# All-token stage of a hybrid trunk layer: the Hyena product moved from GpSimd to VectorE, the turns three tiles later, two loads earlier

## The chip, the cores and the metric

The kernel runs on the 8 cores of one Trainium2 chip. Each core has TensorE (matrix products, results in PSUM), VectorE, ScalarE and GpSimd (elementwise work) and SyncE, whose queue SP issues the DMAs. The engines run their own instruction streams in order and wait for each other through semaphores. The metric is the time on the device in microseconds of the slowest core, the median of the runs.

## The reference

One layer on 2048 latent tokens of width 1024 with 256 context tokens. A normalised `u` is projected into eleven parts. What the changed stage makes is the recurrence of branch A and the start of branch C:

```python
u = layer_norm(h) * (1.0 + scale) + shift
(a_in, a_gate, q, k, v, b_gate, c_in, c_gate, g_a, g_b, g_c) = jnp.split(u @ w_in[l], IN_SPLITS, axis=-1)
xa = dwconv_centred(a_in, lru_conv_w[l], lru_conv_b[l])          # 4 taps
ya_x, ya = rglru_bidir(xa_x, xa, ...)        # r, i = sigmoid(gates of xa); a = exp(log_a);
                                             # b = sqrt(1 - a*a) * (i * xa); h_t = a_t h_{t-1} + b_t, both ways
z = dwconv_centred(c_in, conv_w, conv_b)                         # 3 taps
x0, x1, v = jnp.split(z, 3, axis=-1)
w = x1 * v                                                       # the Hyena product
y = long_conv_bidir(w, h_fwd, h_bwd).astype(w.dtype) + d_skip * w
```

Then follow attention (branch B), the merge of the branches, an output projection and a LayerNorm. All is float32.

## The kernel before

Each core makes the outputs of its own 256 tokens, and it makes `a_in`, `x1` and `v` for all 2048 tokens itself, since the recurrence and the long convolution need every token. A float32 product is made of three TensorE products of a high and a low part (`three`, lines 172 to 174).

The program is a row of blocks. The change touches one of them, the all-token stage (lines 1094 to 1524), and in it the second half. The stage goes over 16 chunks, q = 0 to 15. Chunks 0 to 7 are 256 tokens each of `a_in` (4 tiles of 128 channels, convolved, and stored to `xc_dram`). Chunks 8 to 15 are the same tokens again with 8 tiles each: x1 and v of channel tile 0, x1 and v of channel tile 1, and so on. Beside these runs the recurrence of branch A, one channel tile t = 0 to 3 on every two chunks, so on 16 tiles, which the list of the order numbers o = 0 to 15; chunks 8, 10, 12, 14 hold o = 0 to 7 (the even chunks here) and chunks 9, 11, 13, 15 o = 8 to 15 (the odd ones).

What one tile does: TensorE makes 24 products into one of five PSUM banks `pb`; ScalarE takes the first tap into `cb`, a ring of four (line 1419); VectorE adds the other taps (line 1487, two instructions) and signals `conv_done`. After each second tile GpSimd multiplies x1 and v (line 1329) into `wx`, which holds two chunks, and signals `prd_done`. ScalarE's next taps wait for products that free their part of the ring.

What one turn does: the product of a chunk must stand token by token, so two turns per chunk transpose it on TensorE (line 1381, four transposes each, into the single bank `pw`). ScalarE copies the high part (`wsh`, line 1427), VectorE makes the low part (`wsl`, line 1494), SP stores both (lines 1249 and 1251). A turn on TensorE waits for all four products of its chunk and, because there is one bank `pw`, for the `wsl` of the turn before:

```python
pe.wait_ge(prd_done, NB * (q + 1))
after(pe, wsl_done, n)
```

What the recurrence of a channel tile t does, by o: at o = 1 to 4 the gates on TensorE (line 1373, twelve matrix products a group, on convolved tokens `xc` and weights `lw`) and their sigmoids on ScalarE; at 5 to 7 the decays (exponentials on ScalarE, lines 1500 and 1501 on VectorE) and the input products on GpSimd (line 1334, six in all); at 9 to 11 the roots (line 1506 on VectorE); at 12 the forward scan (line 1512) and at 13 the backward scan and its tail (lines 1514 to 1524) on VectorE. The convolved tokens of the next t are loaded by SP in two pieces (line 1291), once all six input products and all gates of this t are through. GpSimd also makes the low parts `ul` of the tokens of the next chunk (line 1320), at o = 0 to 3 and 8 to 11, and SP's token loads (line 1239) wait for them to free a ring of three.

All engines walk one list, `ORDER` (lines 1150 to 1191), and each takes from it what is its own, so the place of an entry in the list is its place on every engine. For one tile the list has gates, decays and inputs, roots, loads, scans, turns, the tile itself, and last the splitting of the next chunk's tokens. After tile 15 of the last chunk the two turns of that chunk follow.

Of the kernel before, what the change touches and what calls it, by code (L numbers as in the profile page):

```python
# [25 lines left out]
ALU = mybir.AluOpType  # L26
# [10 lines left out]
NB = 512 // P  # L37
# [86 lines left out]
def after(eng, sem, n):  # L124

    if n > 0:
        eng.wait_ge(sem, n)


def build_trunk(nc, a, out):  # L130
# [45 lines left out]
    with top:  # L176
# [28 lines left out]
        PIECES, ORDER = [], []  # L205
# [876 lines left out]
        with ExitStack() as cx:  # L1082
# [52 lines left out]
            def first_tile(q):  # L1135

                return NA * q if q < NCH else NA * NCH + NW * (q - NCH)
# [15 lines left out]
            for q in range(2 * NCH):  # L1153
                per = NA if q < NCH else NW
                for j in range(per):
                    if q == 0 and j + 1 < NA:
                        ORDER.append(("weights", j + 1))
                    if q in (4, 5) and j % 2 == 0:
                        ORDER.append(("weights", NA + 2 * (q - 4) + j // 2))
                    if q == NCH and j < 2:  # L1160
                        ORDER += [("weights", NW + 2 * j), ("weights", NW + 2 * j + 1)]
                    if q >= NCH:

                        t, o = divmod(NW * (q - NCH) + j, 2 * NW)
                        if 1 <= o < 1 + GATES:
                            ORDER.append(("gates", (t, o - 1)))
                        if 5 <= o < 8:
                            ORDER += [("decay", (t, o - 5)), ("input", (t, 2 * (o - 5))), ("input", (t, 2 * (o - 5) + 1))]
                        if 9 <= o < 12:
                            ORDER.append(("root", (t, o - 9)))  # L1170
                        if o in (6, 7) and t + 1 < NB:
                            ORDER.append(("load gates", (t + 1, o - 6)))
                        if 12 <= o < 14:
                            ORDER.append(("scan", (t, o - 12)))
                        if o in (11, 13) and t + 1 < NB:
                            ORDER.append(("load", (t + 1, o // 2 - 5)))
                        if j in (2, 3) and q > NCH:
                            ORDER.append(("turn", 2 * (q - NCH - 1) + j - 2))
                    if 1 <= q < 5 and j % 2:
                        ORDER.append(("gate", 2 * (q - 1) + j // 2))  # L1180
                    if q in (5, 6) and j == 1:
                        ORDER.append(("gate", q + 3))
                    ORDER.append(("tile", (q, j)))
                    if q + 1 < 2 * NCH:

                        ORDER += [("split", (q + 1, k)) for k in range(min(SPLITS[per] * j, KD), min(SPLITS[per] * (j + 1), KD))]
                    if q == NCH - 1 and j in (1, 2):
                        ORDER.append(("load", (0, j - 1)))
                    if q == 2 and j < 2:
                        ORDER.append(("load gates", (0, j)))  # L1190
# [34 lines left out]
            with nc.Block() as block:  # L1225
# [87 lines left out]
                @block.gpsimd  # L1313
                def _(pool):
                    g = nc.gpsimd
                    for what, n in ORDER:
                        if what == "split":
                            q, k = n
                            high_taken(pool, q, k)
                            g.tensor_tensor(ul[:, q % 2, k, :], slice_in(q, k), uh[:, q % 2, k, :].bitcast(F32), ALU.subtract).then_inc(ul_done, 1)  # L1320
                        elif what == "tile" and n[0] >= NCH and n[1] % 2:
                            q, j = n
                            i = first_tile(q) + j
                            pool.wait_ge(conv_done, i + 1)
                            if q == NCH:
                                pool.wait_ge(row_in[0], 96)

                            after(pool, wt_mm, 2 * (q - NCH - 1))
                            g.tensor_tensor(wx[:, q % 2, j // 2, :], cb[:, (i - 1) % 4, :], cb[:, i % 4, :], ALU.mult).then_inc(prd_done, 1)  # L1329
                        elif what == "input":  # L1330
                            t, i = n
                            pool.wait_ge(gate_read, 2 * SEGS * (t + 1))
                            at, width, first = INPUTS[i]
                            g.tensor_tensor(ig[:, at:at + width], ig[:, at:at + width], xc[:, first:first + width], ALU.mult).then_inc(ix_done, 1)
# [127 lines left out]
                def _(dve):  # L1462
                    v = nc.vector
                    st = dve_steps.on(dve)
                    for what, n in ORDER:
# [9 lines left out]
                        elif what == "tile":  # L1475

                            q, j = n
                            i = first_tile(q) + j
                            dve.wait_ge(tap_done, i + 1)
                            o = cb[:, i % 4, :]  # L1480
                            if q < NCH:
                                taps = [(k, lv[:, j, k:k + 1]) for k in (1, 2, 3)]
                            else:
                                t, c = divmod(j, 2)
                                taps = [(1 + k, hv[:, t, 3 + 3 * c + k:4 + 3 * c + k]) for k in (1, 2)]
                            for at, tap in taps:
                                ins = v.scalar_tensor_tensor(o, pb[:, i % BANKS, at:at + CO], tap, o, ALU.mult, ALU.add)  # L1487
                                if at < 3:
                                    st(ins)
                            ins.then_inc(conv_done, 1)  # L1490
                        elif what == "turn":
                            dve.wait_ge(wsh_done, n + 1)
                            after(dve, w_out[n % 2], 32 * (n // 2))
                            v.tensor_tensor(wsl[:, n % 2, :].bitcast(F32R), pw[:, :], wsh[:, n % 2, :], ALU.subtract).then_inc(wsl_done, 1)
                        elif what == "decay":

                            t, o = n
                            dve.wait_ge(a_done, PARTS * t + o + 1)
                            dve.wait_ge(row_mm, 8)
                            st(v.tensor_tensor(h[:, part(o)], rg[:, part(o)], rg[:, part(o)], ALU.mult))  # L1500
                            v.scalar_tensor_tensor(th[:, part(o)], h[:, part(o)], 1.0, th[:, part(o)], ALU.add, ALU.mult).then_inc(sq_ready, 1)
                        elif what == "root":
                            t, o = n
                            dve.wait_ge(root_done, PARTS * t + o + 1)
                            dve.wait_ge(ix_done, NIX * (t + 1))
                            st(v.tensor_tensor(ig[:, part(o)], ig[:, part(o)], th[:, part(o)], ALU.mult))
                        elif what == "scan":

                            t, backward = n
                            fw, bw = slice(0, S_ALL + L - OWN), slice(S_OF - 1, S_ALL + OWN - 1, -1)  # L1510
                            if not backward:
                                st(v.tensor_tensor_scan(th[:, fw], rg[:, fw], ig[:, fw], 0.0, ALU.mult, ALU.add))
                                continue
                            st(v.tensor_tensor_scan(h[:, bw], rg[:, bw], ig[:, bw], 0.0, ALU.mult, ALU.add))

                            dve_steps.add(v.tensor_tensor(pick[:, 0, :], th[:, OWN - 1:S_ALL + L - OWN:OWN], hot[:, :], ALU.mult))
                            st(v.tensor_tensor(pick[:, 1, :], h[:, S_ALL + OWN:S_OF:OWN], hot[:, :], ALU.mult))
                            st(v.tensor_reduce(state[:, :], pick[:, :, :], mybir.AxisListType.X, ALU.add))
                            of, ob = slice(S_OF, S_OB), slice(LS - 1, S_OB - 1, -1)
                            dve_steps.add(v.tensor_tensor_scan(th[:, of], rg[:, of], ig[:, of], state[:, 0:1], ALU.mult, ALU.add))  # L1520
                            st(v.tensor_tensor_scan(h[:, ob], rg[:, ob], ig[:, ob], state[:, 1:2], ALU.mult, ALU.add))
                            st(v.tensor_tensor(th[:, of], th[:, of], h[:, S_OB:LS], ALU.add))

                            v.tensor_tensor(agate[:, t, :], agate[:, t, :], th[:, of], ALU.mult).then_inc(ya_done, 1)
# [600 lines left out]
```

## Time and profile before

| | us |
|---|---|
| median of 3 runs | 1057.67 (1057.54 to 1059.07) |
| the profiled execution | 1060.09 |
| its span on core 2, the slowest | 1058.2 (the others 1039.1 to 1054.9) |

| engine | busy us | share of the span |
|---|---|---|
| TensorE | 910.0 | 86% |
| VectorE | 639.5 | 60% |
| ScalarE | 521.5 | 49% |
| GpSimd | 467.5 | 44% |

The stage runs from 438.7 to about 845 us on core 2, its second half from 554. A row of the trace is one instruction or some alike in a row; idle time before an instruction is named with what ended it. A busy TensorE is not TensorE at its peak, and the granted clock has two levels, 1.00 (2.4 GHz) and 0.50 (1.2 GHz); a share between them is a stretch with some of each. Idle time counts only on the engine that the end waits for.

### The profile page before, as it was taken

To read this page: it belongs to the slowest core of one execution; us is meant where nothing else is said; L and a number is where in the kernel's file an instruction comes from. 1 tells how busy PE (TensorE), PEld (TensorE's weight loads), DVE (VectorE), ACT (ScalarE), POOL (GpSimd) and SP (SyncE) were. 2 spreads that over 40 slices of the span, in tenths; PEclk is the share of its full clock that TensorE was granted. 3 is DMA by queue.
4 is the path that set the end of the run, shared out by engine and by line. 5 is a ranking of instruction groups with operands and counts; after the bars stand their busy time and mean duration, and the time that the engine had idled before them with its cause. 6 is when DMAs were issued, how large, how long until landed. Compare 5 with 4: busy or idle time off the path is not lost. (4 is left out here: it accounts for less than half of the span.)

```text
span 1058.2 us, 16276 instructions; the slowest of 8 cores (1039.1 to 1058.2 us)
## 1 busy us (share of the span) xinstructions
PE 910.0 (86%) x5970; PEld 790.7 (75%) x5970; DVE 639.5 (60%) x1129; ACT 521.5 (49%) x1013; POOL 467.5 (44%) x329
## 2 busy tenths in 40 slices
PE   4587889799899999798998889889899679996795
PEld 1237878678788889688997889879878568775784
DVE  4745981863844434153753774946836748988586
ACT  5535854643656566233556737447366153332451
POOL 0344221240432517344442753925726225777592
PEclk9757989989999999899999999989989889998998
DMA  8946653643656535679562243322410345540571
GB/s 253 353 157 199 191 180 105 199 154 100 186 173 193 186 113 177 213 212 313 157 167 65 71 130 121 90 74 97 128 54 21 127 156 189 193 156 1 144 259 40
DMA packets 89596, 161.30 MB, mean 152 GB/s; under 512 B 9640, under 2 KB 53482, under 8 KB 88365
## 3 DMA queue, kind: packets, MB, share of 16 engines
q1 hardware_dynamic: 87790, 154.50, 46.1%
q0 software_dynamic: 1728, 5.77, 1.4%
q8 instruction: 48, 0.79, 0.3%
q14 instruction: 30, 0.25, 0.1%
HBM read 127.74 MB, written 32.51 MB: 151 GB/s over the span
## 5 line engine op out<-in xcount | busy, mean ns | idle before, releaser
L172 PE MATMUL pb<-uh,wh 128*128 128x260 f32 x768 | 227.5, 296 | 10.3 <-POOL ul L1320 6.8
L174 PE MATMUL pb<-uh,wl 128*128 128x260 f32 x768 | 221.5, 288 | 0.0
L173 PE MATMUL pb<-ul,wh 128*128 128x260 f32 x768 | 221.2, 288 | 0.0
L172 PE MATMUL pp<-uh,wh 128*128 128x256 f32 (+2 forms) x544 | 176.2, 324 | 14.4 <-DVE wl L953 11.1
L173 PE MATMUL pp<-ul,wh 128*128 128x256 f32 (+2 forms) x544 | 170.9, 314 | 0.0
L174 PE MATMUL pp<-uh,wl 128*128 128x256 f32 (+2 forms) x544 | 170.7, 314 | 0.0
L172 PEld LDWEIGHTS pb<-uh,wh 128*128 128x128 f32 x768 | 149.2, 194 | 15.3 <-DVE wl L1468 9.9
L173 PEld LDWEIGHTS pb<-ul,wh 128*128 128x128 f32 x768 | 150.0, 195 | 0.6 <-issue 0.2
L174 PEld LDWEIGHTS pb<-uh,wl 128*128 128x128 f32 x768 | 149.3, 194 | 0.0
L770 POOL TENSOR_TENSOR wl<-wide,wh 128x1024 fp32r<-128x1024 f32 x28 | 67.1, 2396 | 178.5 <-ACT wh L863 178.5
L1320 POOL TENSOR_TENSOR ul<-ur,uh 128x260 fp32r<-128x260 f32 x120 | 106.2, 909 | 83.9 <-ACT uh L1402 60.7
L172 PEld LDWEIGHTS pp<-uh,wh 128*128 128x128 f32 x544 | 106.4, 196 | 30.1 <-DVE wl L953 12.9
L173 PEld LDWEIGHTS pp<-ul,wh 128*128 128x128 f32 x544 | 106.7, 196 | 5.0
L174 PEld LDWEIGHTS pp<-uh,wl 128*128 128x128 f32 x544 | 106.3, 195 | 5.4
L1487 DVE SCALAR_TENSOR_TENSOR wide<-pb,hv,wide 128x256 f32<-128x256 f32 x128 | 60.4, 482 | 74.3 <-ACT wide L1419 71.7
L953 DVE TENSOR_TENSOR wl<-wide,wh 128x1024 fp32r<-128x1024 f32 x28 | 40.2, 1437 | 99.6 <-ACT wh L863 99.6
L1329 POOL TENSOR_TENSOR wide<-wide 128x256 f32<-128x256 f32 x32 | 47.0, 1469 | 116.9 <-DVE wide L1487 116.9
L1419 ACT ACTIVATE wide<-pb,hv 128x256 f32<-128x256 f32 x64 | 36.0, 563 | 105.3 <-PE pb L174 91.2
L1487 DVE SCALAR_TENSOR_TENSOR wide<-pb,lv,wide 128x256 f32<-128x256 f32 x96 | 46.4, 484 | 55.7 <-ACT wide L1419 53.4
L1373 PE MATMUL pg<-wide 128*128 128x256 f32 x192 | 57.1, 440 | 18.6 <-issue 15.3
L788 POOL TENSOR_SCALAR pr<-pr,row_stat 128x1024 f32<-128x1024 f32 x16 | 48.3, 3020 | 51.0 <-DVE row_stat L1052 51.0
L923 ACT ACTIVATE tok<-pt,mod 128x128 f32<-128x128 f32 x176 | 66.5, 466 | 2.2 <-DVE ul L1021 1.2
(276 smaller groups left out, 1958.6 us busy)
## 6 DMA issues: line engine op xcount, KB each, us to landing
wide<-in_w_in SPq DMA_DIRECT2D x58, 512.0 KB, 5.4
ur<-u_dram SPq DMA_DIRECT2D x60, 260.0 KB, 3.6
wm<-in_w_mod SPq DMA_DIRECT2D x8, 1024.0 KB, 11.0
wide<-in_x SPq DMA_DIRECT2D x16, 512.0 KB, 5.1
u_dram<-tok SPq DMA_DIRECT2D x32, 256.0 KB, 3.1
bm<-in_bias SPq DMA_DIRECT2D x8, 768.0 KB, 6.3
wide<-in_near SPq DMA_DIRECT2D x10, 512.0 KB, 7.0
wide<-in_lru_gate SPq DMA_DIRECT2D x8, 640.0 KB, 5.5
```

Of the source, the lines that this page charges most:

```text
L172: pe.matmul(bank, wh, xh, start=first, stop=False)
L173: pe.matmul(bank, wh, xl, start=False, stop=False)
L174: return pe.matmul(bank, wl, xh, start=False, stop=last)
L770: g.tensor_tensor(wl[:, n % RING, :], w[:, n % RAW, :], wh[:, n % RING, :].bitcast(F32), ALU.subtract).then_inc(wl_pool, 1)
L788: g.tensor_scalar(pr[:, h, :], pr[:, h, :], q[:, 4:5], None, ALU.mult).then_inc(scaled, 1)
L923: ins = s_.activation(tok[:, h, x], pt[:, x], ACT.Identity, bias=shift, scale=scale)
L953: v.tensor_tensor(wl[:, n % RING, :], w[:, n % RAW, :], wh[:, n % RING, :].bitcast(F32), ALU.subtract).then_inc(wl_dv, 1)
L1320: g.tensor_tensor(ul[:, q % 2, k, :], slice_in(q, k), uh[:, q % 2, k, :].bitcast(F32), ALU.subtract).then_inc(ul_done, 1)
L1329: g.tensor_tensor(wx[:, q % 2, j // 2, :], cb[:, (i - 1) % 4, :], cb[:, i % 4, :], ALU.mult).then_inc(prd_done, 1)
L1373: mm = pe.matmul(pg[:, i % GBANKS, g * OWN:(g + 1) * OWN], lw[:, PARAM[m], g, :], x, start=True, stop=True)
L1419: s_.activation(cb[:, i % 4, :], pb[:, i % BANKS, at:at + CO], ACT.Identity, bias=bias, scale=tap).then_inc(tap_done, 1)
L1487: ins = v.scalar_tensor_tensor(o, pb[:, i % BANKS, at:at + CO], tap, o, ALU.mult, ALU.add)
```

## The change

Three edits. The product of x1 and v goes from GpSimd to VectorE, where it stands right behind the convolution of the second tile of its pair. The two turns of a chunk go from the third and fourth tile of the next chunk (j = 2, 3) to the sixth and seventh (j = 5, 6), so from o = 2, 3 and 10, 11 to o = 5, 6 and 13, 14; the turns of chunk 15 stay at the end. The two loads of convolved tokens go from o = 11 and 13 to o = 9 and 10, behind the input products at 5 to 7.

```diff
@@ -1172,10 +1172,10 @@
                             ORDER.append(("load gates", (t + 1, o - 6)))
                         if 12 <= o < 14:
                             ORDER.append(("scan", (t, o - 12)))
-                        if o in (11, 13) and t + 1 < NB:
-                            ORDER.append(("load", (t + 1, o // 2 - 5)))
-                        if j in (2, 3) and q > NCH:
-                            ORDER.append(("turn", 2 * (q - NCH - 1) + j - 2))
+                        if o in (9, 10) and t + 1 < NB:
+                            ORDER.append(("load", (t + 1, o - 9)))
+                        if j in (5, 6) and q > NCH:
+                            ORDER.append(("turn", 2 * (q - NCH - 1) + j - 5))
                     if 1 <= q < 5 and j % 2:
@@ -1318,15 +1318,6 @@
                             g.tensor_tensor(ul[:, q % 2, k, :], slice_in(q, k), uh[:, q % 2, k, :].bitcast(F32), ALU.subtract).then_inc(ul_done, 1)
-                        elif what == "tile" and n[0] >= NCH and n[1] % 2:
-                            q, j = n
-                            i = first_tile(q) + j
-                            pool.wait_ge(conv_done, i + 1)
-                            if q == NCH:
-                                pool.wait_ge(row_in[0], 96)
-
-                            after(pool, wt_mm, 2 * (q - NCH - 1))
-                            g.tensor_tensor(wx[:, q % 2, j // 2, :], cb[:, (i - 1) % 4, :], cb[:, i % 4, :], ALU.mult).then_inc(prd_done, 1)
                         elif what == "input":
@@ -1488,6 +1479,13 @@
                             ins.then_inc(conv_done, 1)
+                            if q >= NCH and j % 2:
+                                if q == NCH:
+                                    dve.wait_ge(row_in[0], 96)
+
+                                after(dve, wt_mm, 2 * (q - NCH - 1))
+                                dve.wait_ge(conv_done, i + 1)
+                                v.tensor_tensor(wx[:, q % 2, j // 2, :], cb[:, (i - 1) % 4, :], o, ALU.mult).then_inc(prd_done, 1)
```

In the order, `wide` is one large tile of which `cb`, `wx`, `xc` and `lw` are parts; the lines of the changed kernel from here on are lower by 9 up to the product and by 2 behind it. VectorE in the first odd chunk, before, from the low part of the second turn at o = 11 to the end of the backward scan's tail at o = 13:

```order
L1494 TENSOR_TENSOR wsl<-pw,wsh 128x512
L1487 SCALAR_TENSOR_TENSOR wide<-pb,hv,wide 128x256 x2
L1512 SCALAR_TENSOR_TENSOR th<-rg,ig 128x2048
L1487 SCALAR_TENSOR_TENSOR wide<-pb,hv,wide 128x256 x2
L1514 SCALAR_TENSOR_TENSOR h<-rg,ig 128x2048
L1516 TENSOR_TENSOR pick<-th,hot 128x8
L1517 TENSOR_TENSOR pick<-h,hot 128x8
L1518 TENSOR_REDUCE state<-pick 128x2
L1520 SCALAR_TENSOR_TENSOR th<-rg,state,ig 128x256
L1521 SCALAR_TENSOR_TENSOR h<-rg,state,ig 128x256
L1522 TENSOR_TENSOR th<-th,h 128x256
L1524 TENSOR_TENSOR agate<-agate,th 128x256
```

VectorE at the same place in the changed kernel, from the backward scan at o = 13 to the low part of the second turn at o = 14:

```order
L1512 SCALAR_TENSOR_TENSOR h<-rg,ig 128x2048
L1514 TENSOR_TENSOR pick<-th,hot 128x8
L1515 TENSOR_TENSOR pick<-h,hot 128x8
L1516 TENSOR_REDUCE state<-pick 128x2
L1518 SCALAR_TENSOR_TENSOR th<-rg,state,ig 128x256
L1519 SCALAR_TENSOR_TENSOR h<-rg,state,ig 128x256
L1520 TENSOR_TENSOR th<-th,h 128x256
L1522 TENSOR_TENSOR agate<-agate,th 128x256
L1492 TENSOR_TENSOR wsl<-pw,wsh 128x512
L1478 SCALAR_TENSOR_TENSOR wide<-pb,hv,wide 128x256 x2
L1488 TENSOR_TENSOR wide<-wide 128x256
L1492 TENSOR_TENSOR wsl<-pw,wsh 128x512
```

Both low parts of the odd chunk moved from ahead of the forward scan to behind the backward one, and a product (L1488) stands behind a convolution.

VectorE in the even chunks of t = 1 to 3, before, from o = 2 to the first decay at o = 5:

```order
L1474 CAST uh<-ur 128x260 x2
L1494 TENSOR_TENSOR wsl<-pw,wsh 128x512
L1487 SCALAR_TENSOR_TENSOR wide<-pb,hv,wide 128x256 x2
L1474 CAST uh<-ur 128x260 x2
L1494 TENSOR_TENSOR wsl<-pw,wsh 128x512
L1487 SCALAR_TENSOR_TENSOR wide<-pb,hv,wide 128x256 x2
L1474 CAST uh<-ur 128x260 x2
L1487 SCALAR_TENSOR_TENSOR wide<-pb,hv,wide 128x256 x2
L1500 TENSOR_TENSOR h<-rg 128x1024
L1501 SCALAR_TENSOR_TENSOR th<-h,th 128x1024
```

The same engine and chunks in the changed kernel, from the last split of tokens at o = 3 to the low part at o = 6:

```order
L1465 CAST uh<-ur 128x260 x2
L1478 SCALAR_TENSOR_TENSOR wide<-pb,hv,wide 128x256 x2
L1498 TENSOR_TENSOR h<-rg 128x1024
L1499 SCALAR_TENSOR_TENSOR th<-h,th 128x1024
L1492 TENSOR_TENSOR wsl<-pw,wsh 128x512
L1478 SCALAR_TENSOR_TENSOR wide<-pb,hv,wide 128x256 x2
L1488 TENSOR_TENSOR wide<-wide 128x256
L1498 TENSOR_TENSOR h<-rg 128x1024
L1499 SCALAR_TENSOR_TENSOR th<-h,th 128x1024
L1492 TENSOR_TENSOR wsl<-pw,wsh 128x512
```

Each low part moved from among the token splits to right behind a decay step.

SP's queue around the convolved tokens of t = 2, before, from the gate weights at o = 6, 7 on:

```order
L1299 DMA wide<-in_lru_gate 128x1280 x2
L1239 DMA ur<-u_dram 128x2x260 x2
L1249 DMA wh_dram<-wsh 128x512
L1251 DMA wl_dram<-wsl 128x512
L1239 DMA ur<-u_dram 128x2x260
L1291 DMA wide<-xc_dram 128x1024
L1249 DMA wh_dram<-wsh 128x512
L1251 DMA wl_dram<-wsl 128x512
L1239 DMA ur<-u_dram 128x2x260
L1291 DMA wide<-xc_dram 128x1536
```

The same queue in the changed kernel, from the second piece of the gate weights on:

```order
L1299 DMA wide<-in_lru_gate 128x1280
L1239 DMA ur<-u_dram 128x2x260
L1291 DMA wide<-xc_dram 128x1024
L1239 DMA ur<-u_dram 128x2x260
L1291 DMA wide<-xc_dram 128x1536
L1239 DMA ur<-u_dram 128x2x260 x2
L1249 DMA wh_dram<-wsh 128x512
L1251 DMA wl_dram<-wsl 128x512
L1249 DMA wh_dram<-wsh 128x512
L1251 DMA wl_dram<-wsl 128x512
```

Each piece of the convolved tokens now stands behind two token loads fewer, and all stores of the turns behind both pieces.

## Rows read from the trace of the kernel before

**Rows 1.** Who TensorE waited for, 554 to 845 us: total us, times, longest.

```profile
PE pw L1381 <- POOL wide L1329: 16.4, 5, 6.3
PE pg L1373 <- issue: 15.3, 4, 4.7
PE pw L1381 <- DVE wsl L1494: 3.0, 3, 1.5
```

**Rows 2.** Timeline of TensorE: start, us, instruction, count, [idle before and its releaser].

```profile
601.78 0.66 PE L1381 MATMUL pw<-ident,wide 128*128 128x128 f32 x4 [2.50 <-POOL wide L1329]
...
626.76 0.45 PE L1373 MATMUL pg<-wide 128*128 128x256 f32 x1 [2.87 <-issue]
...
696.60 0.77 PE L1373 MATMUL pg<-wide 128*128 128x256 f32 x1 [4.60 <-issue]
...
768.12 0.76 PE L1373 MATMUL pg<-wide 128*128 128x256 f32 x1 [3.06 <-issue]
...
840.10 1.12 PE L1381 MATMUL pw<-ident,wide 128*128 128x128 f32 x4 [6.33 <-POOL wide L1329]
...
852.32 0.76 PE L172 MATMUL pg<-gh,tabh 128*128 128x512 f32 x1 [8.53 <-DVE gl L1792]
```

**Rows 3.** Timeline of GpSimd.

```profile
593.63 7.41 POOL L1334 TENSOR_TENSOR ig<-ig,wide 128x1024 f32<-128x1024 f32 x4
...
611.30 4.79 POOL L1329 TENSOR_TENSOR wide<-wide 128x256 f32<-128x256 f32 x1 [1.70 <-DVE wide L1487]
616.05 5.58 POOL L1320 TENSOR_TENSOR ul<-ur,uh 128x260 fp32r<-128x260 f32 x2
...
649.62 1.49 POOL L1320 TENSOR_TENSOR ul<-ur,uh 128x260 fp32r<-128x260 f32 x2
```

**Rows 4.** Timeline of the queue SP.

```profile
621.65 0.37 SPq L1239 DMA_DIRECT2D ur<-u_dram  x1
622.13 0.40 SPq L1291 DMA_DIRECT2D wide<-xc_dram  x1
```

**Rows 5.** Timeline of VectorE, first odd chunk, and the first decay of t=1.

```profile
609.02 0.69 DVE L1494 TENSOR_TENSOR wsl<-pw,wsh 128x512 fp32r<-128x512 f32 x1
610.22 1.00 DVE L1487 SCALAR_TENSOR_TENSOR wide<-pb,hv,wide 128x256 f32<-128x256 f32 x2 [0.50 <-ACT wide L1419]
611.14 4.41 DVE L1512 TENSOR_TENSOR_SCAN th<-rg,ig 128x2048 f32<-128x2048 f32 x1
...
616.51 4.57 DVE L1514 TENSOR_TENSOR_SCAN h<-rg,ig 128x2048 f32<-128x2048 f32 x1
621.11 0.54 DVE L1516 TENSOR_TENSOR pick<-th,hot 128x8 f32<-128x8 f32 x1
...
621.96 0.75 DVE L1520 TENSOR_TENSOR_SCAN th<-rg,state,ig 128x256 f32<-128x256 f32 x1
...
623.85 0.42 DVE L1524 TENSOR_TENSOR agate<-agate,th 128x256 f32<-128x256 f32 x1
...
657.93 1.23 DVE L1501 SCALAR_TENSOR_TENSOR th<-h,th 128x1024 f32<-128x1024 f32 x1
```

**Rows 6.** Timeline of ScalarE, the tap of tile o = 4 of t=1.

```profile
653.05 0.56 ACT L1419 ACTIVATE wide<-pb,hv 128x256 f32<-128x256 f32 x1 [1.46 <-PE pb L174]
```

**Rows 7.** Tile products alone, by stretch: us, busy us of each engine (count), clock.

```profile
581.70:599.30 17.60, 17.59 (x144) 17.35 (x144) 2.89 (x6) 2.81 (x5) 1.00 0.25 91
...
669.90:674.20 4.30, 3.11 (x24) 2.93 (x24) 1.09 (x3) 0.56 (x1) 1.00 0.14 32
742.40:747.50 5.10, 4.65 (x24) 4.47 (x24) 0.97 (x2) 0.02 (x1) 0.67 0.06 6
```

**Rows 8.** Instructions of line 1500 on VectorE: count, shortest, median and longest ns.

```profile
L1500 DVE TENSOR_TENSOR h<-rg x12: 1215/1225/2512, 588.5 to 807.8; 128x1024 f32<-128x1024 f32 x12
```

**Rows 9.** Stretches: PE, PEld, DVE, ACT, POOL busy us (count), clock, DMA.

```profile
438.70:446.30 7.60, 6.90 (x29) 6.63 (x30) 1.57 (x1) 1.48 (x3) 5.77 (x7) 0.50 0.93 270
...
852.30:856.00 3.70, 3.68 (x9) 2.93 (x10) 3.26 (x2) 1.44 (x2) 3.70 (x2) 0.52 1.05 402
```

## The prediction

> **What bounds the kernel now.** I read the waits of TensorE in the stretch that the change touches first, then the places of those waits on the four other engines, and last what TensorE's clock does after a wait. From 554 to 845 us (core 2, the slowest) TensorE runs 64 tiles, 16 to each channel tile t, which I number o=0 to 15. Six tiles in a row go by at 17.59/6 = 2.93 us each with no gap [rows 7], so in this stretch the time is TensorE's work plus its waits. Three kinds of wait make nearly all of them [rows 1]: a turn waiting for GpSimd's product (16.4 us, 5 times), a gate group waiting with no releaser named (15.3, 4 times) and a turn waiting for VectorE's low half (3.0, 3 times).
>
> Placed in time: the first turn of each odd chunk, ahead of o=10, waits 2.50 us (601.78 in [rows 2]); the reason is GpSimd, whose product for o=7 stands behind four input products of 7.41 us in all (593.63 in [rows 3]). The turns after the last tile wait 6.33 us (840.10 in [rows 2]). The first gate groups of t=1, 2 and 3 wait 2.87, 4.60 and 3.06 us [rows 2]; the second half of the convolved tokens is issued at 622.13, behind a token load at 621.65 [rows 4], and this one waits for a low half on GpSimd that ends at 616.05+5.58 = 621.63 [rows 3]. VectorE's scans hold GpSimd off there: a product that begins 0.16 us into a scan takes 4.79 us [rows 3, 5].
>
> **What goes.** Turns: 16.4 - 6.3 = 10.1 us of first turns, and of the 3.0 us on the low half the 1.5 that is not at the very end [rows 1]. Gate groups: 2.87+4.60+3.06 = 10.5 us, since both loads now stand at o=9 and 10, ahead of the scans, and input products no longer queue behind products; the fourth wait, 4.7 us, is the stage's start and stays. End: after the last tile come a ScalarE tap of 0.56 [rows 6], a VectorE convolution of 1.00 and the product, 0.46 (0.42 for the same shape and two inputs in SBUF, at 623.85 [rows 5], and the 0.04 gap between dependent steps), so 2.0 us in place of 6.3: 4.3 us. In all 26.4 us.
>
> **What comes: the odd chunk.** The change puts the turns at o=13 and o=14. On VectorE the low half of the first turn (wsl) now stands behind the backward scan and its tail, as the order shows; the transposes of the second turn share one PSUM bank with the first and wait for that low half. TensorE therefore stops ahead of tile 14, with all later tiles behind it. Count from the end of tile 11 on TensorE. VectorE: tap 0.56, convolution 1.00, product 0.46, that is 2.0; the forward scan and convolution of tile 12 from 611.14 to 616.51, 5.37; the backward scan and tail from 616.51 to 623.85+0.42, 7.76; the low half, 0.69 (609.02) and 0.04, all in [rows 5] but for the tap. Sum 15.9. TensorE: tile 12, a turn of 0.66 [rows 2], tile 13: 2.93+0.66+2.93 = 6.5. The wait is 9.4 us. With the backward stretch as short as it would be without the 0.5 us that its first tail step takes at 621.11 it is 8.9; where VectorE comes to the forward scan one root product late (1.2 us, the shortest of that size [rows 8]), 10.6. I take 9.8, nearer the middle, since ScalarE and VectorE lose the slack that the removed turn waits gave them: 4 x 9.8 = 39.2 us.
>
> **The even chunk.** For t=1 to 3 the turns move from among the gate groups, where they waited for nothing, to o=5 and 6. The low half now stands behind the first decay step, whose exponentials ScalarE must first make. Tile 4 ends at 653.05 [rows 6]; TensorE would be at the second turn at 653.05+0.66+2.93 = 656.6; VectorE's decay step ends at 657.93+1.23 = 659.16 [rows 5], the low half at 659.9. Wait 3.3 us; up to 1.3 more where GpSimd's inputs, now earlier, meet that step (2512 ns against 1215 [rows 8]). 3 x 3.3 = 9.9 us. New waits in all: 49.1 us.
>
> **Costs nothing.** VectorE gains 32 products of 0.46 us; those outside the waits above lie beside TensorE's tiles. Between waits GpSimd loses 32 products that nobody then needs. SP waits at o=13 for the low half; behind it stand only the second turn's stores and token loads for the chunk after next (three of four are out by then), and the gate weights, now between the even turns' stores, land some 40 us before use. If that cover went, one 260 KB load (3 to 4 us) would show per t.
>
> **Clock.** Behind a late turn a tile can take 4.65 us at 0.67 of the clock, against 3.11 at 1.00 [rows 7]: 1.5 us lost. Two tiles behind turns and two behind late gates lose that much now, with the gate groups 6 to 10 us. After a wait of 8.53 us (852.32 in [rows 2]) TensorE ran 3.7 us at 0.52 (1.2 GHz, the lower level), and at the start of the stage 7.6 us at 0.50 [rows 9]: half of it is lost, 1.8 to 3.8 us for each of the four long waits, 7.2 to 15.2, and 0 to 5.4 for the three shorter ones (1.8 each at most, taking the smaller price). Against 6 to 10 saved this is -2.8 to +14.6; I take +3, since short waits leave the clock at 1.00 about as often as not.
>
> **Sum.** -26.4 + 49.1 + 3 = +25.7 us. The profiled execution took 1060.1 us, so 1085.8; the median of the runs, 1057.67, lies 2.4 below it: **1083 us**. Bounds: 4 x 8.9 + 9.9 - 26.4 - 2.8 = +16.3, and 4 x 10.6 + 3 x 4.6 - 26.4 + 14.6 = +44.4.
>
> **A rule beside it.** VectorE and GpSimd slow each other here: the square of 128x1024 takes 1215 to 2512 ns [rows 8]. If each product on VectorE met one such instruction ahead of the scans, this would be the second rival below. The Trainium skill, "SBUF — State Buffer", section "SBUF: two separate sides", says that a VectorE operation with two SBUF inputs and a GpSimd operation that reads SBUF take a shared port pair by an exclusive lock, and the later one blocks fully; that speaks against giving VectorE such a product, and the 4.79 us product under a scan agrees with it.
>
> **Rivals.**
> 1. *The forecast*, 0.82: turns held by scans and decay steps, 1083.
> 2. *VectorE locked out by GpSimd*, 0.07: the products at o=9 and 11 each wait for one low half of GpSimd (0.75 us, by the two at 649.62), and each even turn its 1.3: 4 x 1.5 + 3 x 1.3 = 9.9 more, 1093. For it: two such low halves that a scan stretched to 5.58 us (616.05 in [rows 3]). Against: by the scans GpSimd has little left to do.
> 3. *The loads come no earlier*, 0.05: SP would be held ahead of o=9 and 10 by token loads; then 10.5 us of gate waits stay, 1094. Against: with no products on GpSimd its low halves follow ScalarE at once.
> 4. *Not slower*, 0.04: the scans run long only because GpSimd contends for them, as with the square, by 2512/1215. Then 4.41 and 4.57 become 2.1 and 2.2, the tail loses 0.7, and the odd wait is 9.8 - 5.4 = 4.4. The sum is 17.6 + 9.9 - 26.4 = +1.1, less about 3 of clock: 1056. It decides from an odd wait below 4.1 us on. Against: the short scan of 256 at 621.96, with GpSimd idle after 621.63, takes 0.75 [rows 5], no less per element than the long ones.
>
> The last 0.02 is for the turns' waits being covered in a way that I don't see, near 1045.
>
> **How the numbers follow.** The range is the bounds of the sum, 1074 to 1102, less its last microsecond, as all upper prices at once are unlikely: 1074 to 1101; it holds rivals 2 and 3. About 0.2% (2 us) is what a measurement can tell from no change. Slower: 0.82 + 0.07 + 0.05 = 0.94; rival 4 straddles the bound: 0.02 within it; with its other half and the last case, 0.04 faster.
>
> **What would show it.** In the new profile the largest wait of TensorE's turns must be for VectorE's wsl, about 9.8 us four times, at the tile after the backward scan, and about 3.3 us three times at o=6; no waits for a product; gate groups of t=1 to 3 without their 3 to 5 us; last turns 2 us after the last tile. Wrong would be: second turns without a wait, scans near 2 us, or gate groups that still wait.

## The result and the profile after

The changed kernel takes 1094.95 us in the median, the kernel before 1058.37 in runs on the same chip; the ratio is 1.0332, its 95% interval 1.0298 to 1.0366. It is slower by 36.6 us; forecast were 25.3 more, 1083 (1074 to 1101). Ratios, here and below, leave out the executions in which some cores ran at a lower clock; the medians hold all. The profiled execution took 1095.94 us, its span 1094.2 on core 1.

Who TensorE waited for, 554 to 885 us on core 1, against [rows 1] (us in all, times, longest):

```profile
PE pw L1372 <- DVE wsl L1492: 56.8, 8, 12.1
...
PE pg L1364 <- ACT ig L1436: 4.8, 4, 1.4
PE pg L1364 <- issue: 4.7, 1, 4.7
PE pw L1372 <- DVE wide L1488: 2.2, 1, 2.2
```

The three kinds that were to go are gone: no turn but the last waits for a product, and of the gate groups that waited with no releaser only the start of the stage is left (4.7). In their place stand eight waits of turns for VectorE's low half. One of the eight is at the very end, as before.

Timeline of TensorE, the waits of t=0 and t=1 (o=14 of the first odd chunk, the gates, o=6, o=14) and the last turns:

```profile
621.63 1.09 PE L1372 MATMUL pw<-ident,wide 128*128 128x128 f32 x4 [12.13 <-DVE wsl L1492]
...
636.23 1.13 PE L1364 MATMUL pg<-wide 128*128 128x256 f32 x4 [1.42 <-ACT ig L1436]
...
665.56 1.09 PE L1372 MATMUL pw<-ident,wide 128*128 128x128 f32 x4 [4.54 <-DVE wsl L1492]
...
702.07 1.09 PE L1372 MATMUL pw<-ident,wide 128*128 128x128 f32 x4 [10.10 <-DVE wsl L1492]
...
871.85 0.78 PE L1372 MATMUL pw<-ident,wide 128*128 128x128 f32 x4 [2.22 <-DVE wide L1488]
874.12 1.09 PE L1372 MATMUL pw<-ident,wide 128*128 128x128 f32 x4 [1.49 <-DVE wsl L1492]
```

t=2 and t=3 repeat it: 10.11 and 9.35 at o=14, 4.55 and 4.53 at o=6. Why the first is so long stands in the timeline of VectorE, which answers to [rows 5]:

```profile
605.28 1.57 DVE L1504 TENSOR_TENSOR ig<-ig,th 128x1024 f32<-128x1024 f32 x1
606.89 1.00 DVE L1478 SCALAR_TENSOR_TENSOR wide<-pb,hv,wide 128x256 f32<-128x256 f32 x2
607.93 0.42 DVE L1488 TENSOR_TENSOR wide<-wide 128x256 f32<-128x256 f32 x1
608.27 4.42 DVE L1510 TENSOR_TENSOR_SCAN th<-rg,ig 128x2048 f32<-128x2048 f32 x1
612.73 1.00 DVE L1478 SCALAR_TENSOR_TENSOR wide<-pb,hv,wide 128x256 f32<-128x256 f32 x2
613.65 4.41 DVE L1512 TENSOR_TENSOR_SCAN h<-rg,ig 128x2048 f32<-128x2048 f32 x1
...
620.81 0.68 DVE L1492 TENSOR_TENSOR wsl<-pw,wsh 128x512 fp32r<-128x512 f32 x1
...
661.34 1.81 DVE L1498 TENSOR_TENSOR h<-rg 128x1024 f32<-128x1024 f32 x1 [2.02 <-ACT rg L1444]
663.19 1.63 DVE L1499 SCALAR_TENSOR_TENSOR th<-h,th 128x1024 f32<-128x1024 f32 x1
664.74 0.68 DVE L1492 TENSOR_TENSOR wsl<-pw,wsh 128x512 fp32r<-128x512 f32 x1
```

Not one row from 605 to 621 waits for anything: VectorE is behind, and the low half at 620.81 is the thirteenth instruction after the convolution of tile 11 at 606.89. The scans last what they did, 4.42 and 4.41.

The second half of the stage as stretches, from its first gate product to its last transposition, first before (core 2):

```profile
559.10:843.80 284.70, 251.44 (x1768) 234.84 (x1768) 180.00 (x244) 152.56 (x318) 144.90 (x111) 0.93 0.27 86
```

and after (core 1; us, then busy us of PE, PEld, DVE, ACT, POOL, clock, DMA):

```profile
557.50:875.30 317.80, 253.08 (x1768) 239.63 (x1768) 184.05 (x276) 152.74 (x319) 82.07 (x79) 0.88 0.23 77
```

TensorE's idle time, length less busy, went from 33.3 to 64.7 us, its busy time by 1.6. Over the eight cores, with the idle times ahead of TensorE's instructions summed, the mean is +32.1 idle in +34.9 us of length. So nearly all of the 36.6 us lies in this half, and it is waiting. VectorE is 4 us busier and GpSimd 63 less.

### The profile page after: what moved, and what is told of

It is laid out like the page before. It is cut to its first block and busy times, and to the rows that moved or that the text cites. A ratio compares the mean times of both kernels' runs of the same rounds, so it can differ in the third digit from the quotient of the medians.

```text
span 1094.2 us, 16282 instructions; the slowest of 8 cores (1078.3 to 1094.2 us)
## 1 busy us (share of the span) xinstructions
PE 912.0 (83%) x5970; PEld 795.2 (73%) x5970; DVE 642.3 (59%) x1161; ACT 521.6 (48%) x1013; POOL 401.9 (37%) x297
## 5 line engine op out<-in xcount | busy, mean ns | idle before, releaser
L172 PE MATMUL pb<-uh,wh 128*128 128x260 f32 x768 | 231.8, 302 | 8.2 <-POOL ul L1320 7.0
L174 PE MATMUL pb<-uh,wl 128*128 128x260 f32 x768 | 224.3, 292 | 0.0
L173 PE MATMUL pb<-ul,wh 128*128 128x260 f32 x768 | 224.1, 292 | 0.0
L172 PE MATMUL pp<-uh,wh 128*128 128x256 f32 (+2 forms) x544 | 174.6, 321 | 15.1 <-DVE wl L953 10.1
L1320 POOL TENSOR_TENSOR ul<-ur,uh 128x260 fp32r<-128x260 f32 x120 | 92.8, 798 | 250.0 <-DVE uh L1465 151.7
L172 PEld LDWEIGHTS pb<-uh,wh 128*128 128x128 f32 x768 | 152.8, 199 | 13.4 <-DVE wl L1459 7.9
L173 PEld LDWEIGHTS pb<-ul,wh 128*128 128x128 f32 x768 | 153.0, 199 | 0.7 <-issue 0.2
L174 PEld LDWEIGHTS pb<-uh,wl 128*128 128x128 f32 x768 | 152.4, 198 | 0.0
L863 ACT CAST wh<-wide 128x1024 fp32r<-128x1024 f32 x56 | 59.0, 1057 | 13.0 <-PEq L353 7.6
L1372 PE MATMUL pw<-ident,wide 128*128 128x128 f32 x64 | 13.7, 353 | 59.0 <-DVE wsl L1492 56.8
```

Of the source, the lines that this page charges most:

```text
L172: pe.matmul(bank, wh, xh, start=first, stop=False)
L173: pe.matmul(bank, wh, xl, start=False, stop=False)
L174: return pe.matmul(bank, wl, xh, start=False, stop=last)
L863: s_.copy(wh[:, n % RING, :], w[:, n % RAW, :]).then_inc(wh_done, 1)
L1372: mm = pe.transpose(pw[:, t * P:(t + 1) * P], wx[:, q % 2, t, i * P:(i + 1) * P], ident[:, :])
```

## The experiments

The experiments ran on four other chips: the first four on one and the next four on a second, both slower in themselves (the kernel before: 1066.5 and 1067.0 us), the four with earlier scans on two more (1058.0 and 1060.8). So ratios to the runs of before beside them are compared. "Idle" and "length" are TensorE's in the second half of one profiled execution, mean of the eight cores, as above; those of before are from the chip of the result.

| | median us | ratio (95%) | idle | length |
|---|---|---|---|---|
| before | 1058.37 | 1 | 32.8 | 283.4 |
| changed | 1094.95 | 1.0332 (1.0298 to 1.0366) | 64.9 | 318.3 |
| changed, turns back | 1068.04 | 1.0017 (0.9984 to 1.0049) | 32.3 | 285.6 |
| turns alone | 1098.6 | 1.0296 (1.0248 to 1.0344) | 58.4 | 315.3 |
| loads alone | 1062.9 | 0.9967 (0.9940 to 0.9994) | 26.1 | 277.0 |
| product alone | 1066.8 | 1.0000 (0.9970 to 1.0029) | 32.7 | 285.2 |
| changed, turns at 4, 5 | 1067.69 | 0.9989 (0.9952 to 1.0025) | 30.2 | 282.4 |
| changed, inputs later | 1108.71, one run | – | 63.0 | 321.1 |
| loads, turns at 3, 5, GpSimd's product | 1059.01 | 0.9928 (0.9904 to 0.9953) | 24.1 | 275.0 |
| the same, VectorE's product | 1061.2 | 0.9927 (0.9895 to 0.9958) | 25.7 | 276.5 |
| scans earlier, VectorE's | 1048.47 | 0.9904 (0.9870 to 0.9938) | 29.1 | 274.9 |
| scans earlier, GpSimd's | 1047.2 | 0.9872 (0.9828 to 0.9915) | 27.4 | 270.9 |
| and the turn ahead, VectorE's | 1054.61 | 0.9946 (0.9928 to 0.9964) | 33.9 | 277.6 |
| and the turn ahead, GpSimd's | 1055.06 | 0.9946 (0.9926 to 0.9967) | 29.5 | 276.7 |

### One part undone, or one part alone

**The turns put back in the changed kernel.**

```diff
-                        if j in (5, 6) and q > NCH:
-                            ORDER.append(("turn", 2 * (q - NCH - 1) + j - 5))
+                        if j in (2, 3) and q > NCH:
+                            ORDER.append(("turn", 2 * (q - NCH - 1) + j - 2))
```

> The changed kernel with the turns back at the third and fourth tile of a chunk (o=2, 3 and 10, 11); the product stays on VectorE, the loads at o=9 and 10. Theory A (the loss is the turns' wait for VectorE's low half behind the scans and the decay step): the waits of 12 to 10 us and of 4.5 us go, the gate groups of t=1 to 3 don't wait for loads, the first turn of an odd chunk still waits about 2 us for the product of o=7, the last turns about 7 us; about 1044 us, some 50 below the changed kernel and 14 below the one before. Theory B (the product on VectorE is what costs, by sharing the port with GpSimd and loading VectorE): most of the loss stays, 1075 or more.

The 33 us go, so the turns' place is the cause. But nothing is left of the gain that I had expected from the two other parts. TensorE's waits in the same stretch show where it went:

```profile
PE pw L1372 <- DVE wide L1488: 14.1, 5, 7.1
PE pg L1364 <- ACT ig L1436: 11.1, 4, 3.5
PE pw L1372 <- DVE wsl L1492: 10.6, 5, 2.4
```

The turns at o=10 now wait for VectorE's product (1.4 to 1.9 us in place of 2.5 for GpSimd's), those at o=11 2.1 to 2.4 for the low half, the gate groups of t=1 to 3 some 3.4 to 3.5 for ScalarE, and the end 7.1.

**The turns moved in the kernel before, nothing else** (the edit above the other way round).

> The kernel before with the turns alone moved, to o=5, 6 and 13, 14; product on GpSimd, loads at o=11 and 13. Theory A: long waits of TensorE for the low half as in the changed kernel, 9 to 12 us four times and 3.3 us three times (the decay step isn't stretched here, as GpSimd's inputs still stand behind a product), the gates' waits hidden behind them; about 1086 us. Theory B: no slower than before, 1058 or less.

Almost as bad as the whole change, and what I expected within the noise (1086 against 1058.4 would be a ratio of 1.026). The waits at o=14 were 10.07, 9.20, 8.75 and 8.81, at o=6 3.57, 3.58 and 3.56, with the one at the end:

```profile
PE pw L1381 <- DVE wsl L1494: 49.0, 8, 10.1
```

Against 12.13 to 9.35 and 4.53 to 4.55, the other two edits together add 1.2 us in the mean at o=14 and 1.0 at o=6.

**The loads moved alone, and the product moved alone** (the first two edits of the change, each in the kernel before).

> The kernel before with the two loads of convolved tokens alone moved, to o=9 and 10. Theory A: the gate groups of t=1 to 3 lose their waits of 2.9, 4.6 and 3.1 us, the turns keep theirs: about 1046 us. If the loads were held up by token loads on SP (a rival of the prediction): 1058.

> The kernel before with the product alone moved to VectorE; turns at o=2, 3 and 10, 11, loads at o=11 and 13. Theory A: the first turns of odd chunks wait 2 instead of 2.5 us, GpSimd's low halves are through before the scans, so the second load comes earlier too and the gates' waits go; the last turns wait 7 instead of 6.3 us; about 1046 us. Theory B: slower than before, 1065 or more.

The waits for loads go with the first, and the gate groups of t=1 to 3 then wait 1.73, 1.82 and 1.75 us for ScalarE, 5.3 in all, where they waited 0.58 each for it before: of 10.5 us 3.6 come back. The waits for the product stay. In waits:

```profile
PE pw L1381 <- POOL wide L1329: 16.3, 5, 6.3
...
PE pg L1373 <- ACT ig L1445: 5.9, 4, 1.8
```

The product alone is worth nothing (1.0000). It removes the load wait as well, since GpSimd's low halves are through before the scans, but the waits that come are much those of the first experiment:

```profile
PE pw L1372 <- DVE wide L1488: 13.6, 5, 6.6
PE pw L1372 <- DVE wsl L1492: 10.6, 5, 2.4
PE pg L1364 <- ACT ig L1436: 9.8, 4, 3.5
```

The changed kernel with its turns back and the loads alone differ in the product's place only. With it on VectorE TensorE idles 32.3 us in place of 26.1 (30.1 to 36.6 over the cores against 24.5 to 28.5), and the ratio is 1.0017 in place of 0.9967: here the product on VectorE costs TensorE some 6 us.

### A dose, and GpSimd's part

**The turns one tile earlier, at j = 4 and 5** (o=4, 5 and 12, 13), so that only the forward scan and not the backward one stands ahead of the first low half.

> The changed kernel with the turns one tile earlier, at the fifth and sixth tile (o=4, 5 and 12, 13). The low half of an odd chunk's first turn then stands behind the forward scan alone, and that of an even chunk's ahead of the decay steps. Theory A: TensorE waits about 6.5 us ahead of o=13 at t=0 and 4.5 at t=1 to 3, where the changed kernel waits 12.1 and about 10 ahead of o=14, and nothing at o=5; the last turns wait about 3.5. About 25 us less than the changed kernel. If the place of the low half on VectorE is not what holds TensorE, the waits stay as long as in the changed kernel.

The waits at o=13 were 5.60, 4.43, 5.21 and 4.12, and none was left at o=5:

```profile
PE pw L1372 <- DVE wsl L1492: 20.8, 5, 5.6
```

From 9.4 to 12.1 us down to 4.1 to 5.6: the wait goes with the scan that stands in front. The time fell by 3.4%, some 36 us, and not by 25: the waits that I had named add up to that, 22 us of odd and 13.6 of even ones.

**The input products held until VectorE is through its first decay step**, which keeps GpSimd off that step.

```diff
                         elif what == "input":
+                            pool.wait_ge(sq_ready, PARTS * t + 1)
```

> The changed kernel with one wait added on GpSimd: its input products begin only when VectorE's first decay step is through. Theory A with GpSimd as the cause of the even chunk's longer wait: the decay step falls from 1.80 + 1.63 us to 1.22 + 1.23, and the waits ahead of o=6 from 4.5 to about 3.5 us. If GpSimd has no part in it: 4.5 as before.

The first decay step of t=1 is back at its short form, and the wait at o=6 with it. VectorE:

```profile
667.78 1.23 DVE L1499 TENSOR_TENSOR h<-rg 128x1024 f32<-128x1024 f32 x1 [2.02 <-ACT rg L1445]
669.04 1.23 DVE L1500 SCALAR_TENSOR_TENSOR th<-h,th 128x1024 f32<-128x1024 f32 x1
...
673.67 3.39 DVE L1499 TENSOR_TENSOR h<-rg 128x1024 f32<-128x1024 f32 x1
```

and TensorE:

```profile
671.01 1.09 PE L1373 MATMUL pw<-ident,wide 128*128 128x128 f32 x4 [3.58 <-DVE wsl L1493]
```

3.58 in place of 4.54: the extra 1.0 was GpSimd. It was only put off: the next square takes 3.39, and the wait at o=14 of t=0 grew to 14.68 us (the other three 9.06 to 9.24).

### A better list, and what holds it

**The loads of the change, at o = 9 and 10, with turns at j = 3 and 5**, the product on GpSimd and on VectorE. The diff is that of the turns, against the kernel before.

```diff
-                        if j in (2, 3) and q > NCH:
-                            ORDER.append(("turn", 2 * (q - NCH - 1) + j - 2))
+                        if j in (3, 5) and q > NCH:
+                            ORDER.append(("turn", 2 * (q - NCH - 1) + j // 4))
```

> The kernel before with the loads at o=9 and 10 and the turns at the fourth and sixth tile (o=3, 5 and 11, 13), product on GpSimd. The first turn's low half then stands ahead of the scans, and TensorE needs the second's only in the next chunk. Theory A: no turn waits but the last two (about 7 us), the gates wait 1.5 to 2 us for ScalarE: about 15 us below the kernel before (1.4%).

> The same places of loads and turns, but with the product on VectorE (the changed kernel with its turns at o=3, 5 and 11, 13). Theory A: no turn waits but the last two (about 8 us), but VectorE's products lengthen its way through scans and tail, so the gates of the next t wait 3 to 4 us for ScalarE: some 5 to 8 us slower than the same with the product on GpSimd. Theory C (VectorE has room for the products): equal.

Both beat the kernel before by 0.7%, half of what I had expected of the first, and stand alike, which speaks against the 5 to 8 us that I had put on VectorE's product here. No turn but the last waits for more than about 0.5 us in either, yet the gate groups wait, and the end does. ScalarE in the second of them, at the first gates of t=1:

```profile
623.63 0.57 ACT L1410 ACTIVATE wide<-pb,hv 128x256 f32<-128x256 f32 x1 [5.55 <-DVE wide L1488]
624.22 1.28 ACT L1436 ACT_TABLE_LOAD   x1
625.51 0.48 ACT L1436 ACTIVATE rg<-pg,lv 128x256 f32<-128x256 f32 x1
```

The tap of the next chunk's first tile waits 5.55 us for the product of o=12 and 13, which frees its part of `cb` and stands behind the backward scan; the sigmoids come behind that tap.

**The roots and the scans one tile earlier (o = 8 to 10, 11 and 12), turns at j = 3 and 6**, again both ways.

```diff
-                        if 9 <= o < 12:
-                            ORDER.append(("root", (t, o - 9)))
+                        if 8 <= o < 11:
+                            ORDER.append(("root", (t, o - 8)))
-                        if 12 <= o < 14:
-                            ORDER.append(("scan", (t, o - 12)))
+                        if 11 <= o < 13:
+                            ORDER.append(("scan", (t, o - 11)))
```

> The version with the product on VectorE, the early loads and the turns at j = 3 and 5 (label e9_apart_vector, ratio 0.9927), with the roots of a channel tile one tile earlier (o = 8 to 10), its two scans one tile earlier (o = 11 and 12) and the turns at j = 3 and 6. In that version the gate groups of t = 1 to 3 wait 4.3 to 4.9 us for ScalarE and the last turns 8.9 us. Theory A says that both are VectorE's lag behind the scans: ScalarE's first taps of the next chunk wait for the product of o = 12 and 13, which stands behind the backward scan. One tile more between the scans and the end of the chunk (2.93 us) then takes about 2.9 us off each: gates 1.4 to 2.0, end about 6, some 11 to 12 us less idle time, a ratio to before of about 0.982. The second odd turn, at o = 14, now waits for a low half behind only one convolution and one product, at most 0.6 us. Rival theory C: the gates wait for ScalarE's own work (its table load and sigmoids), whatever VectorE does; then the gate waits stay at 4 to 5 us and the ratio at 0.990 to 0.994.

> The same list (loads at o = 9 and 10, roots at 8 to 10, scans at 11 and 12, turns at j = 3 and 6), but with the product left on GpSimd as before. The version without the earlier scans (label e8_apart_gpsimd) stood at 0.9928 with gate waits of 3.6 to 4.4 us and 7.3 us at the end. Theory A: the taps wait there for GpSimd's product of o = 12 and 13, which the backward scan holds off; a tile more takes about 2.9 us off each gate wait (to 1 to 1.5) and about 1 us off the end, where GpSimd's own product (1.5 us and its backlog) stays: 9 to 10 us less idle time, ratio about 0.984. Rival theory C: gate waits stay at 3.6 to 4.4 and the ratio within 0.990 to 0.994. Where the first beats the kernel with the product on VectorE, the move of the product was worth nothing even in the better list.

Both ratios lie above what I had put down (0.9904 and 0.9872 against 0.982 and 0.984), the first clearly. With VectorE's product the gate waits fell to 1.43 each and the end to 5.9, as the theory of VectorE's lag has it, so it is not ScalarE's own work. But a wait that I had overlooked came: the low half of the turn at o=11 stands behind the forward scan of that tile, and the turn at o=14 waits for it.

```profile
PE pw L1372 <- DVE wsl L1492: 16.1, 5, 4.2
...
PE pw L1372 <- DVE wide L1488: 5.9, 1, 5.9
PE pg L1364 <- ACT ig L1436: 5.0, 4, 1.4
```

The version with GpSimd's product is the fastest of all, 0.9872; its interval overlaps those of the other and of the lists without earlier scans, so that it is better than they are is not shown.

**That turn put ahead of the scan in the list**, the last edit, to take this wait away.

```diff
+                        if j in (3, 6) and q > NCH:
+                            ORDER.append(("turn", 2 * (q - NCH - 1) + j // 4))
                         if 11 <= o < 13:
                             ORDER.append(("scan", (t, o - 11)))
```

> The version with the earlier scans (label e10_scans_earlier: second half idle 29.1 us on the mean of the cores, ratio 0.9904) with one edit: in the list the turn stands ahead of the scan of the same tile, so the low half of the turn at o = 11 stands ahead of the forward scan on VectorE. In that version the turn at o = 14 waited 4.24, 4.22, 4.22 and 1.92 us, together 14.6, for this low half, which stood behind the forward scan; its gate groups waited 1.43 us each and its last turns 5.9. The plain sum: those 14.6 us go and nothing else changes, idle time 14 to 15, ratio 0.977. Theory A, by which VectorE's chain through the scans sets the end of each odd chunk: VectorE ends the product of o = 13 at 620.70 in that version and no earlier now, while TensorE and ScalarE come to the next tap 4.2 us sooner (617.4 in place of 621.62); the tap waits 3.3 us for the product, the gate groups of t = 1 to 3 go back to 4 to 5 us and the end to about 8. Then 4 to 6 us of the 14.6 stay, idle time 23 to 25, ratio 0.985 to 0.987.

> The same edit on the version with the product on GpSimd (label e11_scans_earlier_gpsimd: idle 27.4 us, ratio 0.9872, waits for the low half 2.73, 2.30, 2.30 and 1.86 at o = 14, gates 2.1 to 3.7, end 7.0). Plain sum: 9.2 us go, idle time 18, ratio 0.978. Theory A: VectorE and GpSimd are behind the scans, so 2 us more at each gate wait and 1 to 2 at the end come back, idle time 25 to 27, ratio 0.985 to 0.987.

The waits at o=14 went, and more than they had cost came back elsewhere: idle time rose from 29.1 to 33.9 and from 27.4 to 29.5 (by the ratios, only the second pair is clear of its intervals). The plain sum (14 to 15, and 18) falls; the theory of the lag (23 to 25, and 25 to 27) has the place and the sign but is too small. With VectorE's product:

```profile
PE pg L1364 <- ACT ig L1436: 22.1, 4, 7.1
PE pw L1372 <- DVE wide L1488: 9.9, 1, 9.9
```

and ScalarE at the gates of t=1 there:

```profile
619.54 0.56 ACT L1410 ACTIVATE wide<-pb,hv 128x256 f32<-128x256 f32 x1 [8.24 <-DVE wide L1488]
```

The tap now waits 8.24 us for the product, so TensorE came sooner and VectorE did not. The gates took back 5.6 to 5.7 us each for the 4.2 removed. TensorE and ScalarE from the first odd turn to the gates, the scans earlier (core 5):

```profile
596.61 0.60 PE L1372 MATMUL pw<-ident,wide 128*128 128x128 f32 x4
610.03 1.08 PE L1372 MATMUL pw<-ident,wide 128*128 128x128 f32 x4 [4.24 <-DVE wsl L1492]
621.42 1.89 PE L1364 MATMUL pg<-wide 128*128 128x256 f32 x8
622.55 1.28 ACT L1436 ACT_TABLE_LOAD   x1 [0.36 <-PE pg L1364]
```

and with the turn ahead (core 1):

```profile
595.35 0.60 PE L1372 MATMUL pw<-ident,wide 128*128 128x128 f32 x4
604.38 0.60 PE L1372 MATMUL pw<-ident,wide 128*128 128x128 f32 x4
613.42 1.89 PE L1364 MATMUL pg<-wide 128*128 128x256 f32 x8
620.13 1.28 ACT L1436 ACT_TABLE_LOAD   x1
```

TensorE comes to the gates 18.1 us after that turn in place of 24.8, so 6.7 sooner: 4.2 of the wait, and most of the rest because the turn and the tile behind the wait had taken 5.7 us at a granted clock of 0.55, against 3.4 at 1.00 now. The table load ahead of the sigmoids comes only 1.2 us sooner (24.8 in place of 25.9), and the difference, 5.5, is waited at the gates. The theory of the lag had let TensorE come 4.2 us sooner only.

## Why the prediction was right, and where its terms were off

The mechanism is the forecast's: the low half of the first odd turn stands behind the backward scan, TensorE stops ahead of tile 14 four times, and ahead of tile 6 three times. Moving the turns alone gives it, putting them back removes it, and half the scans give half of it. The time lies in the range, 12 us above the forecast value. By its steps:

- **What goes**, 26.4 us: the first turns (10.1 and 1.5) and the end as forecast, 2.22 where 2.0 was summed. The load waits of the gates (10.5) are gone, but gate groups now wait 1.42 us three times for ScalarE; such waits were 2.5 us in all before (`PE pg L1373 <- ACT ig L1445: 2.5, 4, 0.8` in the view of [rows 1]) and are 4.8 after, so 2.3 came that the prediction had no term for.
- **The odd chunk**, 39.2: measured 12.13+10.10+10.11+9.35 = 41.7. The step that failed is the value chosen for how late VectorE comes to the forward scan. In the first odd chunk ScalarE's tap of tile 11 began at 603.38 and ended at 603.95, as the row behind this list shows, and VectorE came to its convolution at 606.89, 2.9 us late; the bound allowed 1.2, and the value taken 0.4. The count itself holds: 9.4 without lateness, and 2.9 on it is 12.3, against 12.13. In t=1 it was late by 0.8 us, which gives 10.2 against 10.10. With the turns alone moved VectorE is 1.0 us late at this place (tap to 601.45, convolution at 602.47), so most of the 2.9 came with the other two edits. That only the first chunk is so late fits with its having no even wait of 4.5 us ahead of it in which VectorE could catch up; this is argued, not shown.
- **The even chunk**, 9.9: measured 13.6. The step named its own upper price, up to 1.3 more where GpSimd's inputs meet the decay step, and I took none of it. They do meet: 1.81 and 1.63 against 1.22 and 1.23, 1.0 us, and without GpSimd the wait is 3.58. That is the even half of rival 2.
- **Costs nothing** is the step that was wrong in kind, though the sum did not show it. VectorE's products do delay TensorE: with the turns at their old place and the loads early they add 6.2 us of idle time, and the product's move alone is worth nothing although it removes the load waits and GpSimd's waits. With the turns moved, product and loads together add 1.2 us to an odd wait. In the better lists no such cost can be told from the ratios (0.9927 and 0.9928, 0.9904 and 0.9872, twice 0.9946). That their cover ends where VectorE is behind, from the decays to the end of the scans, fits with this.
- **Clock**, +3: the second half grew by 34.9 us with 32.1 of idle time, so 2.8. SP behaved as forecast; its low-half store waits up to 13.9 us and no token load shows on TensorE.
- **Rival 2**'s odd half fell: GpSimd's last low half ends at 605.8, and products of VectorE behind it take 0.42 us. **Rival 3** fell, as no gate group waits for a load. **Rival 4** fell: the scans last 4.41 and 4.42 us with GpSimd idle.

ScalarE's tap of tile 11:

```profile
603.38 0.57 ACT L1410 ACTIVATE wide<-pb,hv 128x256 f32<-128x256 f32 x1 [0.73 <-PE pb L174]
```

The sum with the measured waits: 41.7 + 13.6 = 55.3, where 49.1 was forecast. That makes 6.2 of the 11.3 us by which the difference was short (36.6 against 25.3); the gates' waits for ScalarE make 2.3. The 2.8 left lie within the interval, which is 3.6 us to either side.

## What to carry to other kernels

Where an engine runs late through a stretch, a wait that is taken away from the engine it feeds can come back at the next place where the two meet: by the idle time, of 10.5 us of load waits 6.7 were kept off, of 22 us of load and turn waits 8.7, and of 14.6 us in the last edit nothing. So before a step is moved to another engine or place, count how late that engine already is there, and not its busy share alone (VectorE's was 60%). And where several steps share one buffer, as the two turns share `pw`, put the short step that frees it ahead of long ones in its engine's queue, unless that engine's end is what is waited for.

## What the runs showed of the hardware that was not expected

- VectorE waits out the rest of the one GpSimd instruction that runs when it starts, in all the cases read here. The square of 128x1024 takes 1.22 us alone. In the changed kernel the one at 661.34 took 1.81, beside a GpSimd product with 0.73 us to run; with the inputs later the one at 673.67 took 3.39, beside a product that ran to 675.99, 2.32 us more:

```profile
661.34 0.73 POOL L1325 TENSOR_TENSOR ig<-ig,wide 128x256 f32<-128x256 f32 x1
```

```profile
673.43 2.56 POOL L1326 TENSOR_TENSOR ig<-ig,wide 128x1024 f32<-128x1024 f32 x1
```

Both times the extra (0.59 and 2.17) is the rest of that product less 0.14 to 0.15 us. A scan of 128x2048 hardly changed for the same reason: 4.42 us with GpSimd idle, and before 4.57 for the backward one [rows 5], which began when a GpSimd low half had 0.29 us to run (0.75 us from 616.05). In the other direction a product that began 0.16 us into a scan took 4.79 [rows 3]. The Trainium skill, "SBUF — State Buffer", section "SBUF: two separate sides", has the later of two such operations blocked in full for the whole of the other. All four agree.

- The same program took 0.8% longer on two other chips (1066.5 and 1067.0 against 1058.4), at a mean granted clock of 0.91 and 0.90 against 0.93. Some 6 to 9 us lie behind this stage, where the edits change nothing (from the last turn to the end, mean of the cores, 221 to 224 us in the first eight experiments against 215 in all others).
